# Half-width value matmuls, and softmax sums added on GpSimd, in the second half of an attention stage

## The chip, the cores and the metric

The kernel runs on one core of a Trainium2 chip. The metric is the device time of one execution in microseconds, the median of the runs shown. The engines are TensorE (PE, with its weight loads as PEld), VectorE (DVE), ScalarE (ACT), GpSimd (POOL) and the queue engine SyncE (SP).

## The reference

One layer of a streaming encoder on 1024 tokens of width 1024: a combined projection, multi-head attention beside a convolution branch, a gated merge, and a mixture of experts. The change lies in the attention, eight heads of 64 value columns, queries and keys of 96, and a mask by chunks of 64 tokens:

```python
def one_block(args):
    qi, bi = args
    s = jnp.einsum('bqhd,bkhd->bhqk', qi, k, preferred_element_type=jnp.float32) * scale
    q_chunk = (bi * Q_BLOCK + jnp.arange(Q_BLOCK)) // CHUNK
    mask = key_chunk[None, :] <= q_chunk[:, None]
    s = jnp.where(mask[None, None], s, -jnp.inf)
    p = jax.nn.softmax(s, axis=-1).astype(v.dtype)
    return jnp.einsum('bhqk,bkhd->bqhd', p, v)
```

Its output goes through `w_o_mla` to width 1024 and is merged with the other branch.

## The kernel before, in words

Every engine runs a program written out by hand, and semaphores join them. Attention is cut into 16 **items**: item n is head n % 8 with queries 0 to 511 (n below 8) or 512 to 1023 (n from 8). An item has one **step** for each tile of 128 keys that its queries may see: four in the first half, eight in the second. XALL lists all 96 steps x = (n, k), and XOF[n] is the first step of item n. On the last four key tiles of an item only the queries from that tile on count, so the steps are 512, 384, 256 and 128 columns wide there.

On TensorE a step is (loop over XALL in the tensor block):
- `scores_T(x + 2)`, lines 1765 to 1767: the scores of two steps ahead, keys by queries, as three matmuls of rounded operands (high by high, low by high, high by low), into PSUM bank 4 or 5;
- the extra work of `slots(n, k)`: `max_scores` (L1708), with which the row maxima of item n + 2 are found; transposes of queries (`qT`, L1687) and of maxima (`mT`, L1692); in the first half also projections and transposes of the later tiles;
- `pv(x)`, L1778: the values. It is a full fp32 matmul and runs as two passes. Its stationary operand is 128 columns of `vv`, where a block of 64 ones stands between the values of two heads. So one matmul gives the values of a head in 64 rows of PSUM and the softmax sums, 64 times over, in the other 64. Bank 3 or 6 collects an item (VALUE_BANK).

ACT makes `exps(x + 2)` (L896), which turns scores into probabilities in one of three buffers `pT`. After the last step of an item it copies the sums (L929, `prob_sums`) and the values (L930, `attnT`) out of PSUM. DVE reduces the maxima (L1206), makes the low parts of the queries (L1251), and for each pair of items takes reciprocals of the sums (L1331, four pieces) and multiplies (L1336, `normalise`).

The output of attention (`attnT`) and of the convolution (`cv`) is then split into a high part `aT_hi` (ACT, `split_hi`, L906) and a rest `aT_lo` (DVE, `split_lo`, L1325): four pieces of 128x2048, at step 4 of items 12, 13 and 14 (SPLIT_AT) and after the last item. TensorE then runs `branches`: eight units of 48 matmuls (L1599 to L1601), in each first the convolution's half, then attention's. SP starts the loads of the stage behind attention once the last value step and the normalising of all but the last pair are done.

GpSimd has no work in the last 64 steps; its copies of mask rows for items 8, 9 and 10 are made before them. Later, at L1898, TensorE makes three fp32 matmuls of 64 columns as filling, and at L1911 one of a single column; L1616 is filling of full width.

## Time and profile before

| | |
|---|---|
| median of 3 runs | 1171.35 us (1170.82 to 1171.82) |
| the profiled execution, its own time | 1168.59 us |
| its span | 1166.5 us |
| TensorE busy | 1093.4 us, 94% of the span |
| DVE busy | 849.6 us, 73% |
| ACT busy | 572.9 us, 49% |
| GpSimd busy | 326.3 us, 28% |
| granted TensorE clock, mean | 0.983 of full |
| `pv`, L1778, all 192 passes | 79.5 us, 497 ns each |

A busy time is a union of recorded durations. A recorded matmul lasts from its start to the modelled end of its pipeline, so neighbours overlap, and the distance of two starts says more than a duration. The chain of waits counts each stretch once. The 2.1 us between span and time lie around the program.

### The profile page before, as it was taken

The page shows a single profiled execution, that of the slowest core. Times are in us where ns is not written, and L with a number is a line of the kernel's source. Part 1 is how long each engine was busy: PE and PEld are TensorE (multiplying, and loading weights), DVE is VectorE, ACT ScalarE, POOL GpSimd, SP SyncE. Part 2 cuts the span into 40 slices and gives each one's busy share as a digit, 9 for nine tenths or more (in the row PEclk, how much of TensorE's full clock was granted, in tenths as well). Part 3 has the DMA queues.
Part 4 walks back from the last instruction along what each step waited for, and adds up shares of the span by engine and source line. Part 5 has one row for each costly group of instructions (what it writes and reads, how often), then busy time and mean ns, then how long its engine had stood idle before and what let it go on. Part 6 is the DMA issues. An engine that isn't in the chain of part 4 may idle for free.

```text
span 1166.5 us, 15284 instructions
## 1 busy us (share of the span) xinstructions
PE 1093.4 (94%) x5117; PEld 875.6 (75%) x5117; DVE 849.6 (73%) x1087; ACT 572.9 (49%) x730; POOL 326.3 (28%) x323
## 2 busy tenths in 40 slices
PE   6999999999998887999999999988999999899896
PEld 6988888887665555666688888867888888787684
DVE  5448999996446568666456656576999999797894
ACT  5522112122347654455423222225888888787783
POOL 4010000002075541000000000012576777655653
PEclk9999999999999999999999999997999999999998
DMA  6021122322110001000592254576999999999972
GB/s 245 1 64 37 44 90 90 108 94 93 57 37 18 1 1 37 1 1 1 153 317 72 60 181 181 183 214 213 344 349 315 309 311 311 294 311 305 306 254 51
DMA packets 115459, 176.47 MB, mean 151 GB/s; under 512 B 12331, under 2 KB 62678, under 8 KB 115414
## 3 DMA queue, kind: packets, MB, share of 16 engines
q1 hardware_dynamic: 102614, 150.69, 38.9%
q0 software_dynamic: 10432, 16.81, 6.1%
q10 hardware_dynamic: 2368, 8.41, 1.8%
q8 instruction: 24, 0.39, 0.1%
q14 instruction: 21, 0.17, 0.0%
...
## 4 chain that ended last, share of the span: by engine, by line
PE 46%; DVE 6%; DMA 5%; ACT 3%; issue 1%; ACTq 1%; DVEq 0%; POOL 0%; POOLq 0%; SPq 0%
PE pb L1599 11%; PE pb L1601 11%; PE pb L1600 11%; DMA wed_raw<-in_w_e_down 5%; PE pb L1778 4%; PE pb L1929 2%; PE pb L1841 1%; PE pb L1766 1%; PE pb L1767 1%; PE pb L1765 1%; PE pb L1708 1%; ACT wgu_hi L999 1%; DVE prob_sums L1331 1%; PE pb L1832 1%; PE pb L1915 1%
## 5 line engine op out<-in xcount | busy, mean ns | idle before, releaser
L1524 DVE TENSOR_TENSOR wgu_lo<-wgu_raw,wgu_hi 128x2048 fp32r<-128x2048 f32 x72 | 164.9, 2292 | 33.9 <-ACT wgu_hi L999 31.7
L1149 DVE SCALAR_TENSOR_TENSOR cv<-up,dwc,cv 128x1024 f32<-128x1024 f32 x120 | 154.1, 1284 | 3.7
L1599 PE MATMUL pb<-hT_hi,ws_hi 128*128 128x512 f32 x384 | 155.3, 404 | 1.3 <-ACT lnr L877 1.3
L999 ACT ACTIVATE wgu_hi<-wgu_raw 128x2048 fp32r (+1 forms) x72 | 137.9, 1916 | 27.5 <-issue 11.2
L1601 PE MATMUL pb<-hT_hi,ws_lo 128*128 128x512 f32 x384 | 149.8, 390 | 0.0
L1600 PE MATMUL pb<-hT_lo,ws_hi 128*128 128x512 f32 x384 | 149.7, 390 | 0.0
L1599 PE MATMUL pb<-wgu_hi,hgT_hi 128*128 128x512 f32 x288 | 117.3, 407 | 5.6 <-DVE hgT_lo L1528 5.6
L1601 PE MATMUL pb<-wgu_hi,hgT_lo 128*128 128x512 f32 x288 | 113.3, 393 | 0.0
L1600 PE MATMUL pb<-wgu_lo,hgT_hi 128*128 128x512 f32 x288 | 112.4, 390 | 0.0
L726 POOL DMA_INDIRECT out<-yb,rcol x36 | 71.8, 1995 | 103.5 <-ACT yb L1060 48.8
L618 POOL TENSOR_SCALAR rs<-ss 128x1 f32<-128x1 f32 x16 | 5.3, 334 | 308.2 <-ACT h2T L959 293.1
L1556 DVE TENSOR_TENSOR wed_lo<-wed_raw,wed_hi 128x1024 fp32r<-128x1024 f32 x70 | 82.4, 1219 | 8.1 <-ACT wed_hi L1008 8.1
L1599 PEld LDWEIGHTS pb<-hT_hi,ws_hi 128*128 128x128 f32 x384 | 72.3, 188 | 19.1 <-issue 3.8
L1600 PEld LDWEIGHTS pb<-hT_lo,ws_hi 128*128 128x128 f32 x384 | 72.3, 188 | 16.7 <-issue 1.7
L1601 PEld LDWEIGHTS pb<-hT_hi,ws_lo 128*128 128x128 f32 x384 | 72.2, 188 | 15.2
L1008 ACT ACTIVATE wed_hi<-wed_raw 128x1024 fp32r x70 | 70.4, 1054 | 21.9 <-SPq L536 13.6
L896 ACT ACTIVATE pT<-pb 128x512 f32<-128x512 f32 (+1 forms) x96 | 46.6, 489 | 68.2 <-PE pb L1767 68.0
L1778 PE MATMUL pb<-pT,vv 128*128 128x512 f32 (+1 forms) x192 | 79.5, 497 | 0.0
L798 ACT ACTIVATE ws_hi<-ws_raw 128x1024 fp32r<-128x1024 f32 x32 | 33.8, 1059 | 82.4 <-PE pb L1601 49.9
L850 ACT ACTIVATE gring<-pb,vcol 128x1024 f32<-128x1024 f32 x16 | 17.9, 1118 | 113.5 <-PE pb L1601 113.4
L708 POOL TENSOR_TENSOR icol<-stok,zero_i 128x1 int32<-128x1 int32 x34 | 67.2, 1978 | 17.9 <-PE pb L1929 17.9
L1140 DVE TENSOR_TENSOR ws_lo<-ws_raw,ws_hi 128x1024 fp32r<-128x1024 f32 x32 | 39.1, 1224 | 41.9 <-ACT ws_hi L798 39.7
...
## 6 DMA issues: line engine op xcount, KB each, us to landing
...
```

What stands on the lines that cost most here:

```text
L708: g.tensor_tensor(icol[b][:, :], stok[:, bass.ds(count - 1, 1)], zero_i[:, :], ALU.add).then_inc(ic_ok, 1)
L726: g.indirect_dma_start(out=out[0], out_offset=bass.IndirectOffsetOnAxis(ap=rcol[b][:, 0:1].bitcast(U32), axis=0), in_=yb[b][:, :], in_offs ...
L896: a.activation(pT[:, x % 3, c0:CW], pb[:, 4 + x % 2, c0:CW], ACT.Exp).then_inc(ex_ok, 1)
L999: a.activation(wgu_hi[q % 2][:, :, ks, :], raw, ACT.Copy).then_inc(gu_hi, 1)
L1008: a.activation((end_hi if end else wed_hi)[:, h, :], wed_raw[:, bass.ds((e + (DSLOTS - 1)) % DSLOTS, 1), h, :].rearrange("p o f -> p (o f) ...
L1149: i = v.scalar_tensor_tensor(out=cv[:, c, :], in0=src, scalar=w, in1=cv[:, c, :], op0=ALU.mult, op1=ALU.add)
L1524: v.tensor_tensor(wgu_lo[q % 2][:, :, ks, :], wgu_raw[:, bass.ds((e + (SLOTS - 1)) % SLOTS, 1), :, ks, :].rearrange("p o g k f -> p (o g) ...
L1556: v.tensor_tensor((end_lo if end else wed_lo)[:, h, :], wed_raw[:, bass.ds((e + (DSLOTS - 1)) % DSLOTS, 1), h, :].rearrange("p o f -> p (o ...
L1599: t_.matmul(out, w(0), m(0), start=start, stop=False)
L1600: t_.matmul(out, w(0), m(1), start=False, stop=False)
L1601: return t_.matmul(out, w(1), m(0), start=False, stop=stop)
L1778: t_.matmul(pb[:, VALUE_BANK[n % 2], c0:CW], vv[:, k, h // 2, VD * (h % 2):VD * (h % 2) + 2 * VD], pT[:, x % 3, c0:CW], start=(k == 0), st ...
```

## The change

In the second half of attention (items 8 to 15) the sums no longer come out of the value matmul. GpSimd adds the probabilities of an item's eight key tiles (`add_probs`, seven adds an item, into one of three tiles `probs_added`); one matmul of ones per item, 64 columns wide (`misc("sums")`), sums them over the keys. The value matmuls are 64 columns wide: even key tiles go to one half of the PSUM rows, odd ones to the other, two at a time after every second step. ACT copies one half out, DVE adds the other (`join_values`). There are four buffers `pT` for three, and Exp also waits for the add four steps back.

In the first half (items 0 to 7) the 128 wide matmul becomes two of 64 columns, values and ones, on the same probabilities. `vv` holds values alone, and the memset of ones goes.

The last splits are cut finer: instead of four pieces of 2048 columns, three of 2048, one of 1024 at step 4 of item 15, and two of 512 at the end, of which one needs only pair 3. Semaphores of constants are merged (`pad_ok` and `iota_ok` into `consts`), `one32` becomes `ones_f` with 64 columns.

```diff
+PT = 4
-    vv = place("vv", [P, NTILE, HEADS // 2, 3 * VD], F32, R2 + 32 * K)
+    vv = place("vv", [P, NTILE, HEADS, VD], F32, R2 + 40 * K)
-    pT = place("pT", [P, 3, CW], F32, R2 + 22 * K + 512)
+    pT = place("pT", [P, PT, CW], F32, R2 + 32 * K)
+    acc = [place(f"probs_added{i}", [P, CW], F32, QDO + 2 * K * (i + 1)) for i in range(3)]
...
@@ slots (second half)
+                if n % 2 == 0 and n > HEADS and k == 1:
+                    w.append(("sums", n // 2 - 1))
...
-        SPLIT_AT = ((ITEMS - 4, 4), (ITEMS - 3, 4), (ITEMS - 2, 4))
+        SPLIT_AT = ((ITEMS - 4, 4), (ITEMS - 3, 4), (ITEMS - 2, 4), (ITEMS - 1, 4))
+        def branch_source(c):
+            if c < 2:
+                return cv[:, 2 * c:2 * c + 2, :].rearrange("p c (g t) -> p c g t", g=2)
+            if c == 2:
+                return attnT[:, :, 0:2, :].rearrange("p g c t -> p c g t")
+            return attnT[:, :, 2, :] if c == 3 else attnT[:, c - 4, 3, :]
...
@@ sync
                     sp.wait_ge(pv_ok, len(XALL))
+                    sp.wait_ge(acc_ok, len(XALL) - X1)
...
-                    sp.wait_ge(sp_lo, 4)
+                    sp.wait_ge(sp_lo, 6)
...
@@ gpsimd
-            g.memset(vv[:, :, :, VD:2 * VD], 1.0)
+            def add_probs(n, k):
+                x, to = XOF[n] + k, acc[(n - HEADS) % 3]
+                c = slice(col0(n, k), CW)
+                pool.wait_ge(ex_ok, x + 1)
+                if k == 1:
+                    if n - 3 >= HEADS:
+                        b, made = sums_made((n - 3) // 2)
+                        pool.wait_ge(m_full[b], made)
+                    g.tensor_tensor(to[:, c], pT[:, (x - 1) % PT, c], pT[:, x % PT, c], ALU.add).then_inc(acc_ok, 2)
+                else:
+                    pool.wait_ge(acc_ok, x - X1)
+                    g.tensor_tensor(to[:, c], to[:, c], pT[:, x % PT, c], ALU.add).then_inc(acc_ok, 1)
...
@@ scalar
+                if kind == "sums":
+                    act.wait_ge(att_ok, t - 1)
+                    a.activation(psum_[t % 2][:, :], M, ACT.Copy).then_inc(m_free[b], 1)
+                    return
...
-                if x >= 3:
-                    act.wait_ge(pv_ok, x - 2)
-                a.activation(pT[:, x % 3, c0:CW], pb[:, 4 + x % 2, c0:CW], ACT.Exp).then_inc(ex_ok, 1)
+                if x >= PT:
+                    act.wait_ge(pv_ok, x - PT + 1)
+                if x - PT >= X1:
+                    act.wait_ge(acc_ok, x - PT + 1 - X1)
+                a.activation(pT[:, x % PT, c0:CW], pb[:, 4 + x % 2, c0:CW], ACT.Exp).then_inc(ex_ok, 1)
...
-                    a.activation(attnT[v_rows(h), n // HEADS, h // 2, :], pb[v_rows(h), VALUE_BANK[h % 2], :], ACT.Copy).then_inc(val_ok, 1)
-            split_hi(3)
+                    a.activation(attnT[v_rows(h), n // HEADS, h // 2, :], pb[v_rows(h) if n < HEADS else sum_rows(h), VALUE_BANK[h % 2], :],
+                                 ACT.Copy).then_inc(val_ok, 1)
+            split_hi(4)
+            for kind, t in LAST_SUMS:
+                misc(kind, t)
+            split_hi(5)
...
@@ vector
+            def join_values(n):
+                h = n % HEADS
+                dve.wait_ge(val_ok, n + 1)
+                dve.wait_ge(pv_ok, XOF[n + 1])
+                o = attnT[v_rows(h), 1, h // 2, :]
+                v.tensor_tensor(o, o, pb[v_rows(h), VALUE_BANK[h % 2], :], ALU.add).then_inc(join_ok, 1)
...
+                if m > HEADS and k == 0:
+                    join_values(m - 1)
...
@@ tensor
+                if kind == "sums":
+                    pe.wait_ge(acc_ok, XOF[2 * t + 2] - X1)
+                    for h in range(2):
+                        i = t_.matmul(M[v_rows(h), :], ones_f[:, :], acc[(2 * t + h - HEADS) % 3][:, :], start=True, stop=True)
...
-                t_.matmul(pb[:, VALUE_BANK[n % 2], c0:CW], vv[:, k, h // 2, VD * (h % 2):VD * (h % 2) + 2 * VD], pT[:, x % 3, c0:CW],
-                          start=(k == 0), stop=(k == chunks(n) - 1)).then_inc(pv_ok, 1)
+                if n < HEADS:
+                    t_.matmul(V[v_rows(h), :], vv[:, k, h, :], p, start=(k == 0), stop=(k == chunks(n) - 1))
+                    t_.matmul(V[sum_rows(h), :], ones_f[:, :], p, start=(k == 0), stop=(k == chunks(n) - 1)).then_inc(pv_ok, 1)
+                else:
+                    t_.matmul(V[v_rows(h) if k % 2 else sum_rows(h), :], vv[:, k, h, :], p, start=(k < 2), stop=(k >= chunks(n) - 2)).then_inc(pv_ok, 1)
...
-                pv(x)
+                if n < HEADS:
+                    pv(x)
+                elif k % 2:
+                    pv(x - 1)
+                    pv(x)
...
@@ branches
-                            if first and f == 0 and k % 2 == 0:
-                                pe.wait_ge(sp_lo, 1 + k // 2 + 2 * (1 - br_))
+                            if first and br_ and f == 0 and k % 2 == 0:
+                                pe.wait_ge(sp_lo, 1 + k // 2)
+                            if first and not br_ and (f == 0 and k != 1 or k == 3):
+                                pe.wait_ge(sp_lo, 3 if k == 0 else k + 2 + f)
+                            if first and br_ and (f, k) == (0, 2):
+                                for kind, t in LAST_SUMS:
+                                    misc(kind, t)
```

TensorE in steps 1 to 3 of item 9, before (numbers in names tell buffers apart; the shape is what is written):

```order
L1778 MATMUL pb<-pT,vv 128x512
L1765 MATMUL pb<-qT_hi_73,kT_hi 128x512
L1766 MATMUL pb<-qT_lo_74,kT_hi 128x512
L1767 MATMUL pb<-qT_hi_73,kT_lo 128x512
L1692 MATMUL pb<-ident,nmax_177 108x128
L1708 MATMUL pb<-kT_hi,qT_hi_77 128x512
L1778 MATMUL pb<-pT,vv 128x512
L1765 MATMUL pb<-qT_hi_73,kT_hi 128x384
L1766 MATMUL pb<-qT_lo_74,kT_hi 128x384
L1767 MATMUL pb<-qT_hi_73,kT_lo 128x384
L1708 MATMUL pb<-kT_hi,qT_hi_77 128x256
L1778 MATMUL pb<-pT,vv 128x512
```

and with the change:

```order
L1868 MATMUL pb<-pT,vv 64x512 x2
L1848 MATMUL pb<-qT_hi_73,kT_hi 128x512
L1849 MATMUL pb<-qT_lo_74,kT_hi 128x512
L1850 MATMUL pb<-qT_hi_73,kT_lo 128x512
L1775 MATMUL pb<-ident,nmax_180 108x128
L1791 MATMUL pb<-kT_hi,qT_hi_77 128x512
L1848 MATMUL pb<-qT_hi_73,kT_hi 128x384
L1849 MATMUL pb<-qT_lo_74,kT_hi 128x384
L1850 MATMUL pb<-qT_hi_73,kT_lo 128x384
L1791 MATMUL pb<-kT_hi,qT_hi_77 128x256
L1868 MATMUL pb<-pT,vv 64x512 x2
```

The value matmul stood between any two groups of scores; now two groups follow each other, and then come two half-width matmuls.

TensorE at the end of attention, with the change (L1678 to L1680 are the branch matmuls, L1770 the sums):

```order
L1868 MATMUL pb<-pT,vv 64x384
L1868 MATMUL pb<-pT,vv 64x256
L1868 MATMUL pb<-pT,vv 64x128
L1678 MATMUL pb<-aT_hi,ws_hi 128x512
L1679 MATMUL pb<-aT_lo,ws_hi 128x512
L1680 MATMUL pb<-aT_hi,ws_lo 128x512
L1678 MATMUL pb<-aT_hi,ws_hi 128x512
L1679 MATMUL pb<-aT_lo,ws_hi 128x512
L1680 MATMUL pb<-aT_hi,ws_lo 128x512
L1770 MATMUL pb<-probs_added_135,ones_f 64x512
L1770 MATMUL pb<-probs_added_136,ones_f 64x512
L1678 MATMUL pb<-aT_hi,ws_hi 128x512
```

Before, the branch matmuls followed the last value matmul without a break; now two matmuls of sums stand behind the sixth of them.

DVE from the last split in the loop, before (L1140 splits weights, L1331 takes reciprocals, L1336 normalises):

```order
L1325 TENSOR_TENSOR aT_lo<-attnT,aT_hi 128x2048
L1331 RECIPROCAL prob_sums_133<-prob_sums_133 128x128 x2
L1140 TENSOR_TENSOR ws_lo<-ws_raw,ws_hi 128x1024
L1336 TENSOR_TENSOR attnT<-attnT,prob_sums_133 128x512
L1331 RECIPROCAL prob_sums_134<-prob_sums_134 128x128 x4
L1336 TENSOR_TENSOR attnT<-attnT,prob_sums_134 128x512
L1325 TENSOR_TENSOR aT_lo<-attnT,aT_hi 128x2048
```

and with the change (L1383 splits, L1196 splits weights, L1407 joins, L1393 takes reciprocals, L1400 normalises):

```order
L1407 TENSOR_TENSOR attnT<-attnT,pb 64x512
L1393 RECIPROCAL prob_sums_133<-prob_sums_133 128x128
L1196 TENSOR_TENSOR ws_lo<-ws_raw,ws_hi 128x1024
L1400 TENSOR_TENSOR attnT<-attnT,prob_sums_133 128x512
L1383 TENSOR_TENSOR aT_lo<-attnT,aT_hi 128x1024
L1407 TENSOR_TENSOR attnT<-attnT,pb 64x512
L1383 TENSOR_TENSOR aT_lo<-attnT,aT_hi 128x512
L1393 RECIPROCAL prob_sums_134<-prob_sums_134 128x128 x4
L1400 TENSOR_TENSOR attnT<-attnT,prob_sums_134 128x512
L1383 TENSOR_TENSOR aT_lo<-attnT,aT_hi 128x512
```

Behind the last reciprocals stood a split of 2048 columns; now one of 512, and the others lie ahead of them.

## Rows read from the trace of the kernel before

**Rows 1.** Stretches (us): busy time (count) of each engine, granted clock, DMA share, GB/s
```profile
385.00:472.10 87.10, 70.45 (x322) 49.37 (x322) 60.41 (x105) 44.99 (x90) 28.77 (x37) 0.96 0.04 13
472.10:567.70 95.60, 93.76 (x387) 63.73 (x386) 62.40 (x91) 49.28 (x87) 0.00 (x0) 1.00 0.00 1
```

**Rows 2.** The chain of waits from 472.1 to 567.7 us, shares by line
```profile
by line: PE pb L1778 43.0%; PE pb L1766 11.1%; PE pb L1767 11.1%; PE pb L1765 10.7%; PE pb L1708 9.0%; DVE aT_lo L1325 4.8%; ACT aT_hi L906 3.8%; PE pb L1687 1.8%; DVE nmax L1206 1.0%; DVE prob_sums L1331 0.9%; PE pb L1692 0.8%; ACT pT L896
```

**Rows 3.** Stretches of item 9, item 12, items 14 and 15, columns as in rows 1
```profile
484.60:497.10 12.50, 12.50 (x55) 8.70 (x54) 7.61 (x13) 5.81 (x12) 0.00 (x0) 1.00 0.00 1
522.10:536.00 13.90, 12.89 (x54) 8.54 (x53) 10.81 (x15) 8.50 (x14) 0.00 (x0) 1.00 0.01 1
548.90:567.70 18.80, 18.80 (x74) 12.29 (x73) 9.54 (x10) 12.30 (x21) 0.00 (x0) 1.00 0.00 1
```

**Rows 4.** The chain in order of time: start, us, what
```profile
486.24 0.91 PE pb L1778 x2
...
562.31 0.24 PE pb L1767
562.55 0.86 PE pb L1778 x2
...
566.30 1.36 PE pb L1778 x6
```

**Rows 5.** The chain from 437.3 to 472.1 us by line, and L1778 there
```profile
by line: DVE prob_sums L1331 14.3%; DVE nmax L1206 10.4%; PE pb L1778 9.9%; DVE nmax_a L1206 9.3%; PE pb L1708 8.8%; DVE qT_lo L1251 7.5%; DVE qT_hi L1256 6.0%; issue 4.7%; PE pb L1767 3.8%; PE pb L1766 3.8%; PE pb L1765 3.8%; PE pb L1683 3
...
L1778 PEld LDWEIGHTS pb<-pT,vv x30: 186/190/332, 438.0 to 472.0; 128*128 128x128 f32 x30
```

**Rows 6.** Timeline around L1898: what runs at 780.29, the whole; then its durations
```profile
778.74 1.61 PE L1616 MATMUL pb<-ident 128*128 128x128 f32 x13
...
780.28 0.65 PE L1898 MATMUL pb<-gffb,ident 128*64 128x512 f32 x2
...
780.28 1.93 PE L1898 MATMUL pb<-gffb,ident 128*64 128x512 f32 x6
...
L1898 PE MATMUL pb<-gffb,ident x6: 592/592/643, 780.3 to 781.6; 128*64 128x512 f32 x6
```

**Rows 7.** Timeline of TensorE around L1911: start, us, engine, line, operation
```profile
784.81 0.27 PE L1911 MATMUL pb<-ident,btab 128*1 128x64 f32 x2 [0.51 <-DVE btab L1495]
785.01 0.94 PE L1616 MATMUL pb<-ident 128*128 128x128 f32 x6
```

**Rows 8.** GpSimd and DVE from 327 us; then two lines' durations (min/median/max)
```profile
327.75 2.54 POOL L649 TENSOR_TENSOR qn<-qn,ssh 128x768 f32<-128x768 f32 x1
...
331.32 0.74 POOL L655 TENSOR_TENSOR qn<-qn,rtab 128x256 f32<-128x256 f32 x1
332.14 0.72 POOL L656 TENSOR_TENSOR qn<-qn,tmpr 128x256 f32<-128x256 f32 x1
...
327.73 1.23 DVE L1300 TENSOR_TENSOR cv<-cv,lnr 128x1024 f32<-128x1024 f32 x1
...
L649 POOL TENSOR_TENSOR qn<-qn,ssh x8: 1468/1472/2537, 327.7 to 433.9; 128x768 f32<-128x768 f32 x8
...
L653 POOL TENSOR_TENSOR tmpr<-qn,rtab x8: 457/460/464, 330.4 to 435.5; 128x128 f32<-128x128 f32 x8
```

**Rows 9.** Timeline of DVE at the split in item 12
```profile
530.63 2.29 DVE L1325 TENSOR_TENSOR aT_lo<-cv,aT_hi 128x2048 fp32r<-128x2048 f32 x1 [1.29 <-ACT aT_hi L906]
```

**Rows 10.** The end of attention: the chain, then TensorE's timeline
```profile
567.69 0.60 ACT prob_sums L929
...
571.74 0.70 DVE attnT L1336
572.52 1.93 ACT aT_hi L906
...
578.04 0.43 PE pb L1601
...
576.82 0.80 PE L1599 MATMUL pb<-aT_hi,ws_hi 128*128 128x512 f32 x1 [2.32 <-DVE aT_lo L1325]
```

109 lines of the change are left out of this document (71 added, 38 removed).

## The prediction

> **What bounds the kernel now.** I read the views in this order: the stage table, the chain of waits, the timeline of TensorE, then DVE and GpSimd. The first stretch (385 to 472 us) holds the 32 steps of the first eight items, the second (472 to 567.7) the 64 steps of the last eight [rows 1]. In the second TensorE is busy 93.76 of 95.60 us and GpSimd not at all. The chain agrees: the value matmul, L1778, is 43.0% of it, the three score matmuls 33%, DVE's named parts some 7% [rows 2]. So there a microsecond off TensorE is nearly a microsecond off the kernel, until another engine takes over; an ordinary item takes 12.50 us with TensorE full and DVE at 7.61 [rows 3]. A value matmul of 512 columns takes 0.86 us (0.91 in one step of an item), a score matmul of that width 0.24; the steps of 384, 256 and 128 columns together take 1.36 [rows 4]. An item's values thus cost 4 x 0.86 + 0.91 + 1.36 = 5.71 us. In the first stretch TensorE is busy 70.45 of 87.10 us, and the chain runs mostly over DVE: L1778 is 9.9% of its last 34.8 us, 3.4 us [rows 1, 5].
>
> **Values side by side.** Do two matmuls of 64 columns run together? The trace shows it once: L1898 makes three, on rows 0 to 63, 64 to 127, 0 to 63, of two passes each [rows 6]. At 780.29 two instructions are running, and all six take 1.93 us. The last lasts 0.592, so it starts 1.34 us after the first, and the third matmul began one pass (0.43) before that, at 0.91. So two of 64 columns take 0.91 us, where a single one of 128 takes 0.86.
> The turn between full width and half width also shows. L1616 runs 13 in 1.61 us, the last lasting 0.28: 0.11 apart. L1898 starts at 780.28 where the next would have at 780.19: 0.09 for the turn in, and 0.05 is already in the 0.91. For the turn back the nearest row is L1911, one column wide: its second instruction starts at 784.86, streams 64 columns (0.053 at 0.427 us for 512) and full width starts at 785.01, 0.10 later; the six there are 0.13 apart, not 0.11, which makes up to 0.20 in all [rows 7]. I take 0.15. A visit to half width therefore costs 0.05 + 0.09 + 0.15 = 0.29 us over its streaming; the bounds are 0 (the load of weights hidden as in L1778) and 0.5 (both turns at twice the row).
> Second half, per item: four visits instead of eight matmuls. Three at 0.91 + 0.24 = 1.15, and the narrow one, 256 columns beside 128, at 0.43 + 0.29 = 0.72: 4.17 us against 5.71. Saved 1.54 an item, **12.3 us** over eight.
>
> **Sums.** The two matmuls of ones on the added probabilities stand right before a value pair, in its mode, so they cost 0.91 without turns: three times in the loop, **2.7 us**. The fourth lies in the first branch unit with turns of its own, 1.15 us.
>
> **First half.** The 128 wide matmul becomes V and ones of 64 columns each, for the same columns: nothing is gained, and each of 32 visits pays 0.29, 9.3 us of TensorE. How much reaches the end? An item's 1280 columns, in two passes of 0.427 us per 512, take 2.1 us, 0.53 a visit; the last 34.8 us hold 15 visits, 8.0 us of such work, and the chain has 3.4 of it: 0.43 [rows 5]. So **+4.0 us**; at most 0.81 of it (TensorE's busy share there), 7.5, and nothing if the turns are hidden.
>
> **GpSimd.** 56 adds are new. A two-input operation takes 0.46 us at 128 columns and 0.725 at 256 [rows 8]: 2.1 ns a column, so 1.26 at 512, 0.99 at 384. An item's seven cost 4 x 1.26 + 0.99 + 0.73 + 0.46 = 7.2, and with 0.08 between two (331.32 + 0.74 to 332.14) 7.8 us. TensorE's item becomes 12.50 - 1.54 + 0.34 = 11.3 us, so GpSimd is hidden in six items. But the first L649 took 2.54 us and not 1.47: beside it DVE ran a 1.23 us operation with two inputs in SBUF [rows 8]. So GpSimd stands still for about 0.87 of such a DVE operation. Items 14 and 15 are short (18.80 us together, less 3.1: 15.7 [rows 3]) and hold 6.6 us of those: aT_lo 2.29 and a half of it, ws_lo twice 1.2, the normalising 0.7. GpSimd needs 15.6 + 5.7 = 21.3 us there, and Exp waits for the add four steps back. Three adds may be late without harm, 4 us; about 1.6 is left, and the last sums make TensorE wait for the last adds: **+2.5 us**, between 0 and 6.
> The Trainium skill (GPSIMD Engine Reference, section 3.1's table) states 4497 ns for an add of 2048 columns of fp32. By that, an estimate, 512 columns would take 1.12 us and this term would fall to about 1.5. The trace's narrow rows lie higher, and I keep them.
>
> **DVE.** Per item one join of 64x512 is added (about 0.6, as ACT's copies of that shape); DVE goes from about 8.2 to 8.8 of 11.3 us, hidden. The reciprocals and the normalising keep their number. DVE's cover is gone where it is blocked: in item 12 it waits 1.29 us for aT_hi and then makes aT_lo for 2.29 [rows 9], and that item takes 13.90 [rows 3]. TensorE may be two score pieces ahead; with shorter steps that is less time, about 0.5 us lost in each of items 12 and 13: **+1.0 us**. ACT loses eight copies and gains four; no waits. The removed memset and the merged semaphores lie far from the chain: 0.
>
> **The end of attention.** Now after the last value matmul (566.30 + 1.36 = 567.66 [rows 4]) come a copy of 0.60, 3.4 us of reciprocals (568.3 to 571.74), the product 0.70, aT_hi 1.93 and aT_lo 2.29 [rows 9, 10]; TensorE, out of work, idles 2.32 us and then finds the clock halved: some six matmuls 0.43 instead of 0.23 apart, 1.2 us [rows 10]. After: six conv matmuls 1.4, sums 1.15, copy 0.6, reciprocals 3.4, product 0.7, hi and lo of a quarter tile 0.6 + 0.7, handovers 0.6: ready at 9.2 us. TensorE first needs it after 45 matmuls at 0.23 and the sums, 11.5 us. The idle and slow clock go, -3.5, sums +1.15: **-2.35 us**. Late next would be the last adds, priced above. Nothing behind is changed, so the gain is carried to the end.
>
> **Sum**: -12.3 + 2.7 + 4.0 + 2.5 + 1.0 - 2.35 = -4.45 us. The profiled execution took 1168.59 us, so 1164.1; the median of the runs is 1171.35, 2.8 above it, and less 4.45 that is 1166.9. I say **1167.0**.
>
> **Rivals.**
> 1. *Turns hidden.* If weights load ahead across the turn, each visit costs 0.29 less: second half -9.3, first half -4.0, DVE costs 1 more. -17 us, 1154. For it: the cost of a turn back rests on one pair of rows. Against: the late start at 780.28. Chance 0.16.
> 2. *The first half pays for the second (slower).* Turns at 0.5 instead of 0.29, and the 32 visits of the first eight items on the path by 0.81: there 32 x 0.5 x 0.81 = 13.0, and 32 x 0.21 = 6.7 less saved in the second. -12.3 + 6.7 + 2.7 + 13.0 + 2.5 + 1.0 - 2.0 = +11.6, 1183. With the share at 0.43 it decides from a visit cost of about 0.4. For it: in the first half each item's steps are short, with transposes and DVE around. Chance 0.13.
> 3. *GpSimd becomes the engine that sets the pace.* If each add slowed by 2.54/1.47, an item's adds take 13.0 us, more than the 12.50 of now: +4 to +9 in the loop, +4.0 in the first half, and the tail waits: +14, 1185. It decides from 1.75 us for an add of 512. For it: rows 8. Against: the median L649 took 1.47, though DVE worked beside most of them, and most DVE operations here read PSUM or have one input. Chance 0.08. The Trainium skill (GPSIMD Engine Reference, Key points) names contention with DVE instructions of two SBUF inputs; by that rule, the trace agrees.
> 4. *They don't run side by side.* With passes strictly in order (first, then its second with the other's first, then the last) a pair is three passes, 1.28 us: the second half saves nothing, sums and first half cost more, about +13, 1184; fully one after the other, 1197. Against: two started at 780.28, not one; but there both read one tile, here the second half's two read different ones. Chance 0.06. The Trainium skill (TensorE: Matmul & The Clock Gate, Part 3) has matmuls starting in program order; by that rule it would be the three passes.
>
> **Numbers.** The forecast has 0.57, between 1160 and 1172, of which 0.12 lies within 0.2% (2.3 us, about what a measurement can tell from no change). Faster: 0.45 + 0.16 = 0.61. Same: 0.12, and 0.04 from mild forms of the rivals: 0.16. Slower: 0.23. The range goes from rival 1 to near rivals 2 and 3: 1154 to 1178, which leaves out under 0.2.
>
> **What would show it.** Right: starts of a value pair together and 0.43 later again; 0.2 to 0.35 us more between score matmuls than streaming; items 9 to 11 at 11.1 to 11.5 us instead of 12.50; the first stretch 3 to 5 us longer; adds of 512 at 1.2 to 1.3 us, stretched beside aT_lo; no idle before L1599's successor at the end of attention, but one before the last sums. Wrong: ordinary items at 10 us (turns hidden) or over 12; ACT's Exp waiting for GpSimd in items 9 to 11; four starts 0.43 apart; the first stretch unchanged or 8 us longer.

## Result and profile after

| | before | after |
|---|---|---|
| median | 1170.82 us of 5 runs | 1179.65 us of 5 runs (1176.76 to 1181.46) |
| profiled execution: time, span | 1168.59, 1166.5 us | 1179.65, 1177.8 us |
| TensorE, GpSimd busy | 94%, 28% | 94% (1105.2 us), 33% (390.4 us) |
| granted clock, mean | 0.983 | 0.978 |

The changed kernel is slower: 1.0093 times the time of before, 95% interval 1.0073 to 1.0114. A second set of 10 runs gave 1.0061 [1.0042, 1.0079]. The forecast was 1167.0, with up to 1178 in the range. Five executions of the experiments below took 1373 to 6100 us and are in no ratio.

I compare the profiled executions at the first value matmul of an item and at the end of the last. Item 0 starts at 385.31 before and 385.01 after, item 8 at 471.96 and 480.14, the last value matmul ends at 567.65 and 574.73, the last matmul of the branches at 658.79 and 667.83. So the change loses 8.2 us in the first eight items, wins 1.1 in the last eight, and loses 2.0 behind them. With the pairs, the first value matmul of item 8 comes one step later than before, and this moves some 0.7 to 0.9 us from the second stretch into the first. The first score matmul of item 8's third step is the same work in both kernels: it starts at 469.78 before and 477.26 after. From there to the end of the last value matmul it is 97.87 before and 97.47 after, so the loop of the last eight items wins 0.4 us. The last 2.3 of the spans' 11.3 arise in stages that the change doesn't touch, where the two executions had their halvings of the clock at different places.

The two stretches of attention after the change (columns as in [rows 1], then items 8, 9 and 12 and 14 with 15 as in [rows 3]):

```profile
385.00:480.10 95.10, 84.01 (x386) 45.45 (x385) 61.63 (x106) 45.28 (x89) 30.02 (x38) 0.93 0.04 12
480.10:574.70 94.60, 88.69 (x396) 48.00 (x394) 70.19 (x99) 47.81 (x82) 62.42 (x53) 0.98 0.00 1
480.10:491.80 11.70, 11.60 (x57) 6.67 (x55) 8.04 (x14) 5.61 (x11) 7.42 (x8) 1.00 0.00 1
491.80:504.80 13.00, 11.66 (x56) 6.64 (x55) 10.01 (x16) 4.99 (x10) 7.21 (x8) 1.00 0.01 2
531.20:543.70 12.50, 11.45 (x55) 6.58 (x51) 10.14 (x15) 6.99 (x11) 8.30 (x8) 1.00 0.00 0
558.20:574.70 16.50, 15.87 (x72) 7.61 (x68) 12.02 (x11) 11.43 (x18) 12.58 (x10) 0.98 0.00 0
```

In the last eight items TensorE's busy time fell by 5.1 us and the stretch by 1.1. An even item takes 11.64 us and not 12.48; an odd one takes 13.0 and 0.91 for the sums. In item 9 DVE is busy 10.01 us where it had 7.61 [rows 3]; 0.67 of that is the new join of values, some 1.2 are two operations that take longer (below), and the rest belongs to the next item, because the window is 0.5 us longer. The clock column shows 0.93 and 0.98 where before it showed 0.96 and 1.00.

The pair itself, in TensorE's timeline of the changed kernel (start, us, engine, line, operation):

```profile
485.10 0.41 PE L1791 MATMUL pb<-kT_hi,qT_hi 104*128 104x384 f32 x1
485.44 1.07 PE L1868 MATMUL pb<-pT,vv 128*64 128x512 f32 x4
486.44 0.50 PE L1848 MATMUL pb<-qT_hi,kT_hi 108*128 108x512 f32 x1
486.78 0.40 PE L1849 MATMUL pb<-qT_lo,kT_hi 96*128 96x512 f32 x1
...
488.63 0.40 PE L1791 MATMUL pb<-kT_hi,qT_hi 104*128 104x512 f32 x1
488.96 0.65 PE L1868 MATMUL pb<-pT,vv 128*64 128x256 f32 x4
489.54 0.50 PE L1848 MATMUL pb<-qT_hi,kT_hi 108*128 108x512 f32 x1
489.88 0.39 PE L1849 MATMUL pb<-qT_lo,kT_hi 96*128 96x512 f32 x1
```

Four passes, of 512 columns beside 384, take 1.00 us until the next matmul, so two do run side by side. The 1.00 is 0.14 over the 0.86 of a single matmul, and the first score matmul behind it takes 0.34 and not 0.24, 0.10 more. For the turn in, the matmul in front is compared with its like: L1791 with 384 columns takes 0.34 us until the pair begins, and score matmuls of that width elsewhere in the item 0.17 to 0.18, so some 0.17 for the turn. This visit costs 0.17 + 0.14 + 0.10 = 0.41 us over its streaming. It is the dearest of the four. At the other one shown, behind 512 columns, the turn in is 0.33 less the 0.23 to 0.24 of a score matmul, 0.10; the four passes take 0.58 where 256 columns stream in 0.43, 0.15 more; and the same 0.10 follows: 0.35. Over item 8 the visits cost 0.37, 0.34, 0.41 and 0.35, on average 0.37. I had 0.29. Why the turn in is longer behind 384 columns the rows don't say.

The item gives more: 12.48 - 5.71 + 3.01 of streaming (three pairs of 0.86, one of 0.43) + 4 visits = 11.62 makes 0.46 for a visit. The difference is not a cost of visits. Most of it is a wait for DVE at the item's end:

```profile
490.78 0.62 DVE L1262 TENSOR_REDUCE nmax<-pb 128x1 f32<-128x512 f32 x1
...
491.06 0.40 PE L1850 MATMUL pb<-qT_hi,kT_lo 96*128 96x512 f32 x1
...
491.56 0.30 PE L1791 MATMUL pb<-kT_hi,qT_hi 104*128 104x128 f32 x1
```

L1791 starts 0.50 us behind L1850 and not 0.24. Its PSUM bank comes free when DVE's reduce ends at 491.40, and it starts 0.15 behind that; it is so in items 8 and 10 of three kernels (this one, e2 and e3, which has no adds). So TensorE waits 0.26 us for DVE in an even item; before, L1708 stood 0.24 behind the same matmul.

What holds up the odd items is seen in item 9. The chain of waits there (start, us, what) leaves TensorE for DVE:

```profile
488.66 0.75 DVE qT_lo L1309
...
491.44 1.08 DVE nmax L1266
...
493.15 0.67 DVE attnT L1407
493.82 0.87 DVE prob_sums L1393
...
495.01 1.28 DVE attnT L1400
...
496.32 0.70 DVE qT_hi L1314
```

The timelines of GpSimd, DVE and TensorE at the same place, put together:

```profile
491.22 2.69 POOL L726 TENSOR_TENSOR probs_added<-probs_added,pT 128x512 f32<-128x512 f32 x2 [0.36 <-ACT pT L943]
491.44 1.07 DVE L1266 TENSOR_TENSOR nmax<-nmax,nmax_a 128x4 f32<-128x4 f32 x1
...
494.48 1.26 POOL L726 TENSOR_TENSOR probs_added<-probs_added,pT 128x512 f32<-128x512 f32 x1 [0.56 <-ACT pT L943]
494.93 1.36 DVE L1400 TENSOR_TENSOR attnT<-attnT,prob_sums 128x512 f32<-128x512 f32 x1
495.15 0.35 PE L1791 MATMUL pb<-kT_hi,qT_hi 104*128 104x256 f32 x1 [0.52 <-DVE nmax L1262]
...
497.88 0.47 PE L1791 MATMUL pb<-kT_hi,qT_hi 104*128 104x512 f32 x1 [0.82 <-DVE nmax_a L1262]
```

Two lines' durations (count, then ns min/median/max, first and last start, forms):

```profile
L726 POOL TENSOR_TENSOR probs_added<-probs_added,pT x48: 456/1267/2404, 479.6 to 577.5; 128x512 f32<-128x512 f32 x24, 128x384 f32<-128x384 f32 x8, 128x256 f32<-128x256 f32 x8, 128x128 f32<-128x128 f32 x8
L1266 DVE TENSOR_TENSOR nmax<-nmax,nmax_a x8: 161/336/1067, 465.4 to 554.6; 128x4 f32<-128x4 f32 x8
```

The join of four maxima, L1266, takes 1.07 us while an add runs, against 0.16 at best, and ends at 492.51, when the add that began before it ends (492.49); the product L1400 takes 1.36 (0.685 at best). Both have two inputs in SBUF. DVE falls behind, and TensorE waits 0.52 and 0.82 us for maxima. I had priced GpSimd standing still for DVE; here DVE stands still for GpSimd.

The end of attention in TensorE's timeline, and the first loads behind it (SP's queue):

```profile
575.92 0.39 PE L1680 MATMUL pb<-aT_hi,ws_lo 128*128 128x512 f32 x1
578.13 1.08 PE L1770 MATMUL pb<-probs_added,ones_f 128*64 128x512 f32 x4 [1.82 <-POOL probs_added L726]
579.14 0.69 PE L1678 MATMUL pb<-aT_hi,ws_hi 128*128 128x512 f32 x1
...
580.06 0.63 PE L1680 MATMUL pb<-aT_hi,ws_lo 128*128 128x512 f32 x1
580.49 0.63 PE L1678 MATMUL pb<-aT_hi,ws_hi 128*128 128x512 f32 x1
...
613.09 0.50 PE L1678 MATMUL pb<-aT_hi,ws_hi 128*128 128x512 f32 x1 [0.79 <-DVE ws_lo L1196]
...
578.14 4.67 SPq L511 DMA_DIRECT2D gates<-gates_kept  x4
```

The idle 2.32 us of [rows 10] is gone. In its place TensorE waits 1.82 us for the last add, works for 1.01 on the sums, and finds the clock halved (starts 0.43 apart) as before. SP's loads begin at 578.14, 3.41 us behind the last value matmul (before: 567.80, 0.15 behind), and 35 us later TensorE waits 0.79 for weights.

### The profile page after: what moved, and what is told of

Read it like the earlier page. It is cut to its first block, busy times and chain, and to the rows that moved or that the text cites. A ratio compares the mean times of both kernels' runs of the same rounds, so it can differ in the third digit from the quotient of the medians.

```text
span 1177.8 us, 15583 instructions
## 1 busy us (share of the span) xinstructions
PE 1105.2 (94%) x5197; PEld 856.8 (73%) x5197; DVE 858.4 (73%) x1097; ACT 570.8 (48%) x728; POOL 390.4 (33%) x378
## 4 chain that ended last, share of the span: by engine, by line
PE 38%; DMA 10%; DVE 6%; ACT 2%; SPq 2%; issue 2%; POOL 1%; ACTq 0%; DVEq 0%; POOLq 0%
PE pb L1678 9%; PE pb L1680 9%; DMA wed_raw<-in_w_e_down 9%; PE pb L1679 9%; PE pb L2025 2%; SPq L511 2%; PE pb L1868 1%; PE pb L1848 1%; PE pb L1937 1%; PE pb L1791 1%; PE pb L1850 1%; PE pb L1849 1%; POOL probs_added L726 1%; DVE prob_sums L1393 1%; PE pb L1928 1%
## 5 line engine op out<-in xcount | busy, mean ns | idle before, releaser
L1678 PE MATMUL pb<-hT_hi,ws_hi 128*128 128x512 f32 x384 | 155.3, 404 | 1.3 <-ACT lnr L922 1.3
L1680 PE MATMUL pb<-hT_hi,ws_lo 128*128 128x512 f32 x384 | 149.7, 390 | 0.0
L1678 PE MATMUL pb<-wgu_hi,hgT_hi 128*128 128x512 f32 x288 | 116.8, 406 | 7.8 <-DVE hgT_lo L1607 7.4
L1680 PE MATMUL pb<-wgu_hi,hgT_lo 128*128 128x512 f32 x288 | 113.1, 393 | 0.0
L1678 PEld LDWEIGHTS pb<-hT_hi,ws_hi 128*128 128x128 f32 x384 | 72.3, 188 | 19.1 <-issue 3.8
L1680 PEld LDWEIGHTS pb<-hT_hi,ws_lo 128*128 128x128 f32 x384 | 72.2, 188 | 15.0
L1196 DVE TENSOR_TENSOR ws_lo<-ws_raw,ws_hi 128x1024 fp32r<-128x1024 f32 x32 | 39.3, 1230 | 46.2 <-ACT ws_hi L840 45.4
## 6 DMA issues: line engine op xcount, KB each, us to landing
wout<-in_w_out SPq DMA_DIRECT2D x1, 4096.0 KB, 14.8
```

The source lines that it names most:

```text
L1196: v.tensor_tensor(ws[1][:, u % 2, :, :], ws_raw[:, u % 2, :, :], ws[0][:, u % 2, :, :].bitcast(F32), ALU.subtract).then_inc(u_lo, 1)
L1678: t_.matmul(out, w(0), m(0), start=start, stop=False)
L1680: return t_.matmul(out, w(1), m(0), start=False, stop=stop)
```

## The experiments

All ratios are to the kernel before, run on the same chip. In the kernels with pairs in the second half (all but before, e1, e7 and e10) "second" begins one step later, and in e6, e9 and e11 three, which is why they have no entry. Compared with those four, 0.7 to 0.9 us more belong to their "second", and except in e4 that much less to their "first". "First" is from item 0's first value matmul to item 8's (in e4 from the second step of each), "second" from there to the end of the last value matmul, of the profiled execution.

| run | ratio [95%] | first | second | mean granted clock of the runs |
|---|---|---|---|---|
| before | 1 | 86.65 | 95.69 | 0.980 to 0.982 |
| changed kernel | 1.0093 [1.0073, 1.0114] | 95.13 | 94.59 | 0.976 |
| the same again | 1.0061 [1.0042, 1.0079] | 97.64 | 94.55 | 0.978 |
| e1 first half alone | 1.0043 [1.0021, 1.0064] | 96.80 | 95.72 | 0.980 |
| e2 first half undone | 1.0012 [0.9989, 1.0035] | 87.55 | 92.97 | 0.980 |
| e3 adds left out | 0.9998 [0.9976, 1.0019] | 99.12 | 90.87 | 0.976 |
| e4 first half paired | 1.0025 [1.0006, 1.0044] | 89.55 | 94.60 | 0.980 |
| e5 DVE steps moved | 0.9998 [0.9977, 1.0020] | 89.98 | 94.89 | 0.979 |
| e6 visits of four | 0.9996 [0.9975, 1.0017] | | | 0.977 |
| e7 one per visit | 1184.98 us, one run | 89.51 | 115.46 | 0.984 |
| e8 DVE steps spread | 0.9961 [0.9938, 0.9983] | 90.43 | 88.96 | 0.980 |
| e9 spread, and four | 0.9948 [0.9927, 0.9970] | | | 0.982 |
| e10 before, aT_lo spread | 0.9971 [0.9949, 0.9993] | 89.20 | 93.68 | 0.981 |
| e12 weights first | 1.0074 [1.0048, 1.0100] | 94.71 | 94.62 | 0.977 |
| e11 e9, weights first | 0.9957 [0.9941, 0.9974] | | | 0.981 |

### e1: the first half alone

```diff
-                t_.matmul(pb[:, VALUE_BANK[n % 2], c0:CW], vv[:, k, h // 2, VD * (h % 2):VD * (h % 2) + 2 * VD], pT[:, x % 3, c0:CW],
-                          start=(k == 0), stop=(k == chunks(n) - 1)).then_inc(pv_ok, 1)
...
+                if n < HEADS:
+                    t_.matmul(V[v_rows(h), :], vv[:, k, h // 2, 2 * VD * (h % 2):2 * VD * (h % 2) + VD], p, start=(k == 0), stop=(k == chunks(n) - 1))
+                    t_.matmul(V[sum_rows(h), :], vv[:, k, h // 2, VD:2 * VD], p, start=(k == 0), stop=(k == chunks(n) - 1)).then_inc(pv_ok, 1)
...
```

> The kernel before with one part of the change: in the first eight items the value matmul is two of 64 columns (V and ones side by side); the second half is as before. Theory A (each visit to half width costs about 0.42 us, as two score matmuls beside a visit show it in the changed kernel, and over half of the 32 lies on the path): +6 to +8 us against before, first value matmul of the second half some 7 us later than before's 472. Rival B (0.29 a visit with a share of 0.43, as I predicted; the rest of the lateness comes from other parts of the change, as the moved V copies or four buffers for pT): +3 to +5. Rival C (turns are hidden there): within 1 us of before.

+0.43%, 5.0 us with an interval of 2.5 to 7.5: A and B both lie in it, C is out. The stretches (columns as in [rows 1]):

```profile
381.80:478.60 96.80, 85.74 (x383) 45.31 (x382) 61.03 (x105) 45.05 (x89) 27.90 (x35) 0.90 0.04 11
478.60:574.30 95.70, 93.85 (x387) 63.82 (x386) 62.39 (x91) 49.26 (x86) 0.00 (x0) 1.00 0.00 1
```

The second stretch is that of before to 0.03 us. The first is 10.1 longer (10.15 by first visits), but at a clock of 0.90 where before had 0.96: 9.7 us of lost clock against 3.5. If all of that reached the end, 4 us are left for the turns; it may have been less than all, and then they are more. Direct from the trace: set beside the same step before, each of the four widths of a visit costs 0.34 us of TensorE, 32 visits 11 us. Of these 5.0 reach the end, a share of 0.46 (by the interval 0.23 to 0.68) where I had 0.43.

### e2: the first half undone

```diff
-    vv = place("vv", [P, NTILE, HEADS, VD], F32, R2 + 40 * K)
+    vv = place("vv", [P, NTILE, HEADS // 2, 3 * VD], F32, R2 + 32 * K)
...
+            g.memset(vv[:, :, :, VD:2 * VD], 1.0)
...
-                    t_.matmul(V[v_rows(h), :], vv[:, k, h, :], p, start=(k == 0), stop=(k == chunks(n) - 1))
-                    t_.matmul(V[sum_rows(h), :], ones_f[:, :], p, start=(k == 0), stop=(k == chunks(n) - 1)).then_inc(pv_ok, 1)
+                    t_.matmul(V, vv[:, k, h // 2, VD * (h % 2):VD * (h % 2) + 2 * VD], p, start=(k == 0), stop=(k == chunks(n) - 1)).then_inc(pv_ok, 1)
...
```

(pT's four buffers lie elsewhere; the fourth waits until the gates are stored.)

> The changed kernel with the first half as it was: one matmul of 128 columns on V beside a block of ones. The second half keeps the pairs, sums and adds. Theory A: 6.5 to 7.5 us less than the changed kernel, ratio to before about 1.002 to 1.004, and the second half still takes as long as before's (gain eaten in the loop). Rival B (the first half's turns cost 4, the rest is the start of the second half): 4 us less, ratio 1.006. Rival D (a later start of the second half moves its collisions, so the gain there grows when the first half is short): 10 us or more less, ratio under 1.000.

1.0012, under A's 1.002 to 1.004, whose values lie in the interval; D's "under 1.000" is not shown. So everything in the change but its first half comes to about nothing, where I had forecast -8.45 us. Item by item, e2 less before: -0.84, +1.41, -0.89, +1.41, -1.44, +0.30, -0.84, -1.83 for items 8 to 15, -2.72 in all; item 15 is counted one step shorter there, and from item 8's third step on the second half takes 96.02 us for 97.87, 1.85 less. Theory A had it as long as before. The pairs win 0.86 in items 8 and 10 and the odd items 9 and 11 give back more.

### e3: the adds left out

```diff
-            for n_ in range(HEADS, ITEMS):
-                for k in range(1, chunks(n_)):
-                    add_probs(n_, k)
...
-                        i = t_.matmul(M[v_rows(h), :], ones_f[:, :], acc[(2 * t + h - HEADS) % 3][:, :], start=True, stop=True)
+                        i = t_.matmul(M[v_rows(h), :], ones_f[:, :], own_tile[0][:, :, :].rearrange("p i t -> p (i t)"), start=True, stop=True)
```

> The changed kernel without the 56 adds on GpSimd and the waits on them; the sums' matmuls read a tile of constants in their place, so the outputs' softmax sums are not computed. Left out: the addition of the probabilities. Theory E (adds and DVE operations with two inputs in SBUF hold each other up in odd items, and the last adds come late at the end of attention): items 9 and 11 go from 13.9 to about 12.3 us, the wait of 1.82 us before the last sums and the slow clock behind it go; 5 to 8 us less than the changed kernel in all. Rival F (odd items are long because the second-half turns and sums cost TensorE more; the adds are hidden): under 2 us less, only the wait at the end goes.

Items 9 and 11 take 12.31 and 12.30 us, and 7 to 11 us go in all, where theory E had 5 to 8. The durations of the two DVE lines that had stretched:

```profile
L1260 DVE TENSOR_TENSOR nmax<-nmax,nmax_a x8: 163/164/455, 468.1 to 553.0; 128x4 f32<-128x4 f32 x8
L1394 DVE TENSOR_TENSOR attnT<-attnT,prob_sums x8: 681/684/693, 425.2 to 579.2; 128x512 f32<-128x512 f32 x8
```

Their longest fall from 1.07 to 0.46 and from 1.76 to 0.69 us. The 0.46 stands at 479.18, ahead of item 8, beside a cast on GpSimd (479.01 to 479.62) and ends with it; the six behind it take 0.16 to 0.17. Theory E holds; F is out. The stretches:

```profile
382.60:481.70 99.10, 88.38 (x388) 47.51 (x387) 61.71 (x106) 45.36 (x89) 28.36 (x36) 0.88 0.04 11
481.70:572.50 90.80, 87.92 (x395) 48.02 (x394) 65.51 (x99) 47.76 (x82) 0.00 (x0) 0.98 0.00 1
```

The wait of 1.82 us for the sums goes too, and no halving follows it. Of the odd item's 13.90, 1.6 us are the meeting of DVE and GpSimd, and 12.31 - 11.60 = 0.7 the sums. The first stretch, whose code is that of the changed kernel, is 4 us longer here at a clock of 0.88: how often the clock is halved differs between executions. In item 13 TensorE waits 1.37 us for DVE without any adds, and the clock is halved behind it, as in the changed kernel.

### e4: the first half paired

```diff
-                if n < HEADS:
-                    pv(x)
-                elif k % 2:
+                if k % 2:
                     pv(x - 1)
                     pv(x)
```

> The changed kernel, but the first half too multiplies the values of two steps in one visit to half width: 16 visits instead of 32, the same matmuls. Theory A (visits cost, 0.42 us each, a bit over half on the path): 3 to 4 us less than the changed kernel, ratio 1.006. Rival G (64 column work itself or the moved layout costs, not the turns): no gain, within 1 us of the changed kernel. Rival H (later values hold up Exp or the copies at an item's end): 1 to 3 us more.

1.0025 against 1.0061 and 1.0093: 4 to 8 us less for 16 visits less, so A, not G or H. It is more than A's 3 to 4: at 0.34 us each the 16 visits are 5.4 us of TensorE, and at e1's share half of that would reach the end. The clock of 0.980 for 0.976 and 0.978 goes the same way; how the rest comes about isn't shown.

### The changed kernel again, and e5 to e7

> The changed kernel once more, on the chip of the three that follow: ratio 1.006 to 1.011. Its profile tells how far stretches of halved clock differ between two executions of one program: if the clock falls at other places than in the first profile (385 to 391, 448 to 453, 470 to 473, 554 to 559), the place of a single dip is chance and the lateness of 7.3 us at the start of the second half is partly chance too; if at the same places, it belongs to the kernel.

This profile runs 2.1 us ahead of the first at item 8. Counted in steps of the work, the halvings at the first items, at the end of the first stretch (470 in the first profile), in item 13 (555) and behind the last sums (578) are there again; the one at 449 is not, and two others are (396 to 399, 434 to 437). So most belong to the kernel and some to the execution.

e5 moves two DVE steps of e2:

```diff
-                        v.tensor_tensor(m, m, nmax_a[:, :], ALU.min).then_inc(mxc_ok, 1)
+                        v.tensor_reduce(out=m, in_=nmax_a[:, :, :], axis=AX.X, op=ALU.min).then_inc(mxc_ok, 1)
...
-                if m % 2 and m >= 3 and k == m // HEADS:
+                if m % 2 and m >= 3 and k == (6 if HEADS < m < ITEMS - 1 else m // HEADS):
```

> The changed kernel with the first half undone (as in the run of that name) and two DVE steps changed: the two columns of maxima are joined by a reduce of one tile (one input in SBUF, not two), and the normalising of items 9, 11 and 13 comes at step 6, when GpSimd waits for Exp, not at step 1. Theory E (adds and DVE operations with two inputs in SBUF hold each other up): items 9 and 11 go from 13.90 to 12.3 to 12.6 us, the reduce takes some 0.2 us in place of 1.07; 2.5 to 4 us less than the run with the first half undone, ratio to before 0.998 to 0.999. Rival F (DVE has simply too much to do in odd items): items 9 and 11 stay above 13.4.

Half a miss: items 9 and 11 take 13.30 and 13.28 us, the ratio 0.9998 says nothing either way beside e2's. The timelines of DVE and TensorE:

```profile
485.64 0.16 DVE L1272 TENSOR_REDUCE nmax<-nmax_a 128x4 f32<-128x8 f32 x1
...
495.67 1.72 DVE L1406 TENSOR_TENSOR attnT<-attnT,prob_sums 128x512 f32<-128x512 f32 x1
...
498.14 0.30 PE L1797 MATMUL pb<-kT_hi,qT_hi 104*128 104x128 f32 x1 [0.97 <-DVE nmax_a L1268]
```

With one input in SBUF the join takes 0.16 us under a running add (485.42 to 486.68), where with two inputs it took 1.07. But the product, issued behind qT_lo, met the next item's adds and took 1.72.

e6 adds visits of four steps (seven buffers for pT, the last sums six matmuls later):

```diff
-                elif k % 2:
-                    pv(x - 1)
-                    pv(x)
+                elif k % 4 == 3:
+                    for back in (3, 2, 1, 0):
+                        pv(x - back)
```

> The run with the DVE steps moved, and besides: in the second half the values of four steps are multiplied in one visit to half width (16 visits instead of 32; pT has seven buffers there), and the last sums come six conv matmuls later. Theory A (a visit costs 0.45 us): even items 11.6 go to 10.7, odd ones to 11.4, 6 to 7 us less in the loop; the wait of 1.82 us before the last sums goes or shrinks to 0.5; ratio to before 0.992 to 0.994. Rival G (not the visits cost but the 64 column matmuls): items stay at 11.6. Rival H (GpSimd with 7.8 us of adds and its stalls, or DVE, is then the bound): items at 11.2 or more, a gain under 3 us.

Items 8 and 9 take 11.15 and 12.04 us: G is out, and H holds in part, for TensorE now waits 0.33 us in each for a maximum. A visit with two pairs costs no more than one with a single pair. The narrower in item 8 takes 1.43 us from its first start (482.90) to the next matmul (484.33) for 1.29 of streaming, 0.14 over it; with 0.10 ahead and 0.10 behind, that is some 0.35. In items 12 and 13 TensorE waits 1.75 us for DVE in each (to 531.41 and 546.71), and the clock is halved at 532 and from 545.7 to 552.5, the second time from within the wait. These two items take 15.30 and 16.31 us, and the gain of the others is lost there.

e7 is e2 with `pv(x)` at every step, one matmul of 64 columns per visit:

> The changed kernel with the first half undone, and in the second half one value matmul of 64 columns per visit, so that none runs beside another: eight visits an item. Theory A (side by side halves the stream of 5.7 us an item, a visit costs 0.45 us over it): a visit of 512 columns 0.86 + 0.45 = 1.3 us, an item 12.5 + 8 x 0.4 = 15.7 us, +35 us for the second half. If turns cost 0.29, an item is 14.8. If pairs did not run side by side (each of the two streams in full), an item would be only 4 x 0.45 = 1.8 longer than the changed kernel's, 13.4.

TensorE's timeline of one such visit:

```profile
485.60 1.07 PE L1873 MATMUL pb<-pT,vv 128*64 128x512 f32 x2
486.60 0.50 PE L1854 MATMUL pb<-qT_hi,kT_hi 108*128 108x512 f32 x1
486.94 0.40 PE L1855 MATMUL pb<-qT_lo,kT_hi 96*128 96x512 f32 x1
```

A single one takes the same 1.00 us as the pair did: the second one costs nothing on top, which rules rival 4 out. Items without sums take 15.11 and 15.15 us, so a visit with one matmul costs (15.13 - 12.48) / 8 = 0.33. Theory A's 0.45 would have made it 15.7, the forecast's 0.29 made it 14.8. The second stretch is 19.8 us longer than before's, and not 35. No wait for DVE stands in these items, and so the item's price agrees with the single visit's: 0.33 to 0.35 with one matmul (e7), with a pair (changed kernel, e1) and with two pairs (e6), up to 0.41 behind 384 columns.

### e8, e9, e10: DVE's steps spread

e8 takes e5, with the product at step 5 (behind the item's maxima, ahead of qT_lo), the last sums later, and:

```diff
-                v.tensor_tensor(branch_part(aT[1], c), branch_source(c), branch_part(aT[0], c).bitcast(F32), ALU.subtract).then_inc(sp_lo, 1)
+                i = v.tensor_tensor(branch_part(aT[1], c)[:, j], branch_source(c)[:, j], branch_part(aT[0], c)[:, j].bitcast(F32), ALU.subtract)
+                if half != 0:
+                    i.then_inc(sp_lo, 1)
...
+                for half in range(2):
+                    if (m, k - 2 * half) in SPLIT_AT[:-1]:
+                        split_lo(SPLIT_AT.index((m, k - 2 * half)), half)
```

> The changed kernel with the first half undone and DVE's work laid around GpSimd's: maxima joined by a reduce, the normalising of items 9, 11 and 13 at step 5 (at step 6 it met the next item's adds and took 1.72 us), each aT_lo of 2.29 us in items 12, 13 and 14 in two halves two steps apart, and the last sums six conv matmuls later. Theory E (what the second half loses beside its turns are DVE operations that meet GpSimd's adds or come in one long piece): items 9 and 11 at 12.3 us (13.90 with only the first half undone), the waits of 1.05 and 1.25 us in items 12 and 13 under 0.5, the wait of 1.82 us before the last sums under 0.5; 5 to 7 us less than the run with the first half undone, ratio 0.994 to 0.997. Rival I (the clock takes it back: TensorE's shorter items leave it idle elsewhere and it is halved more often): items as in theory E, but the mean granted clock 0.977 or less and a ratio of 0.998 or more.

Items 9 and 11 take 12.11 and 12.10 us, the second stretch 88.96, 4.0 less than e2's; the ratio fits theory E and the clock of 0.980 speaks against I. A miss is item 12, where the wait stayed (1.03 us), and behind attention a longer wait for weights appears (TensorE's timeline):

```profile
534.86 0.30 PE L1803 MATMUL pb<-kT_hi,qT_hi 104*128 104x128 f32 x1 [1.03 <-DVE nmax_a L1268]
...
567.32 1.08 PE L1782 MATMUL pb<-probs_added,ones_f 128*64 128x512 f32 x4 [0.47 <-POOL probs_added L728]
...
601.41 0.50 PE L1690 MATMUL pb<-aT_hi,ws_hi 128*128 128x512 f32 x1 [2.86 <-DVE ws_lo L1202]
```

e9 is e8 with e6's visits of four:

> The same, and visits of four steps in the second half with seven buffers for pT. Theory A and E: 16 visits less at about 0.4 us where DVE doesn't wait: another 3 to 6 us less, ratio 0.990 to 0.994. Rival H (DVE is the bound at 11.1 us an item): even items stay at 11.15, 1 to 3 us less than the run with the DVE steps spread alone. Rival I: the clock falls more often, ratio above 0.996.

Item 8 takes 11.14 us, with a wait of 0.34 for a maximum, as H has it; 0.9948 lies between the two. It can't be told from e8.

e10 is the kernel before with the halves of aT_lo as in e8:

> The kernel before, with only the two halves of each aT_lo two steps apart in items 12, 13 and 14: what of the last two's gain has nothing to do with the values side by side. Item 12 took 13.97 us there and item 13 12.88 against 12.48 of the others. Theory E: 1 to 2 us less than before, ratio 0.998 to 1.000. If the half operations move the waits instead, no change.

Items 12 and 13 take 12.90 and 11.87 us (13.97 and 12.88), the second stretch 2.0 less; the ratio of 0.9971, 3.4 us, is more than the 1 to 2 of theory E, but has 0.998 in its interval. So of the 5 us that e8 wins over the kernel before, this step has a good part alone, and e8's and e9's intervals overlap with e10's. That the values side by side add anything to it isn't shown by the times, only by the second stretch: from item 8's third step on it is 91.87 us in e8 against 95.86 in e10, 4.0 less.

### e12, e11: weights first

```diff
-                if c >= 2:
-                    sp.wait_ge(u_hi, u - 1)
...
+                for c_ in (1, 2, 3) if c == 1 else () if c in (2, 3) else (c,):
+                    u = IN_UNITS + c_
+                    if c_ >= 2:
+                        sp.wait_ge(u_hi, u - 1)
```

> The changed kernel with one thing moved: the weights of branch units 2 and 3 are loaded before the gates, while the DMA engines are idle, since they need not wait for the last add; the gates still wait for it. In the changed kernel the first load after attention starts 3.41 us behind the last value matmul (574.73 to 578.14), before 0.15 us. Theory K (what the end of attention costs more is this wait of SP and the full DMA engines behind it, so weights come late): the wait of 0.79 us for ws_lo goes, the branches end 1 to 3 us earlier counted from the last value matmul (93.1 now), ratio to before 1.003 to 1.006. Rival L (the gates are then what comes late, or later stages take it back): no change, ratio 1.006 to 1.009.

> The run with the DVE steps spread and visits of four, with the same move of the loads. There TensorE waited 2.88 us for ws_lo. Theory K: this wait goes, from the last value matmul to the end of the branches 89 to 90 us instead of 92.25, ratio to before 0.991 to 0.993. Rival L: the gates' products on DVE come late in turn and TensorE waits for a free bank; no gain, ratio 0.995.

From the last value matmul to the end of the branches: 91.99 us in e12 (93.10 in the changed kernel), 88.53 in e11 (92.25 in e9), and in both no wait for ws_lo is left. K holds for the place. Of e11's 3.7 us some 0.9 only moved: ahead of the last value matmul TensorE waits 1.22 us for ACT there and 0.31 in e9. The whole doesn't show the gain: e11's ratio lies in e9's interval, e12's in that of the changed kernel.

## Why the prediction was wrong

| term | forecast | the runs |
|---|---|---|
| loop, eight items of pairs | -12.3 | -6.9 (8 x 0.86, items 8 and 10 of e2) |
| sums in the loop | +2.7 | +2.1 (3 x 0.7, e3) |
| first half | +4.0 | +5.0, 2.5 to 7.5 (e1) |
| GpSimd | +2.5, in items 14 and 15 | +3.2, in items 9 and 11 (e3) |
| DVE, items 12 and 13 | +1.0 | 0 (e2: -1.14 for the two, of which pairs and sums make -1.02) |
| end of attention | -2.35 | +2.0 |
| clock | not in the sum | 0.002 to 0.005 lower |

**The step that failed first is the loop's 1.54 us an item**, from a visit at 0.29 us = 0.05 + 0.09 + 0.15 and TensorE full throughout. The item won 0.86. Of the 0.68 that are missing, 0.32 are the four visits: 4.49 us and not 4.17. The turn in came out at 0.09 to 0.10 in three of them and at 0.17 in the fourth. What was mis-sized is the turn back: 0.14 over the single matmul and 0.10 behind it make 0.24, and I had 0.05 + 0.15. The row of L1911 gave up to 0.20 for the turn and I took 0.15. Another 0.26 is a term that I put at nothing: with shorter steps TensorE waits for DVE's maxima in even items too, where I had called DVE hidden. The last 0.10 I can't place. Over eight items it is 5.4 us. Rival 2's threshold, "from a visit cost of about 0.4", is close to the 0.37 measured, and I gave it 0.13.

**First half.** The term was sound: 0.34 us a visit for 0.29, and 0.46 of it at the end for 0.43, within an interval that would allow half as much or half as much again.

**GpSimd.** The add of 512 took 1.27 us (1.26 forecast), and an item's adds fit in. But I let only GpSimd stand still. DVE's operations with two inputs in SBUF are held as well, until the add ends, which weighs most on the shortest: 0.16 became 1.07 us. So it hit the items that I called hidden, wherever DVE was on TensorE's path; the rule of the Trainium skill that I named beside rival 3 (GPSIMD Engine Reference, Key points) was the warning, and I had let it act in one direction only; here the runs agree with it in both. In items 14 and 15 what I expected didn't come in the loop; the lateness showed as the 1.82 us before the last sums.

**The end of attention** is the second step that failed: -2.35 forecast, +2.0 measured, 4.4 us apart. I had the last adds priced and not TensorE's wait for them here, and nothing for the loads. The idle 2.32 us went. The sums cost 1.01 (1.15 forecast with both turns), the last add 1.82, weights 0.79: +1.3 of the +2.0. The slow clock that I had dropped came back behind the new wait. And I had passed over the queue in front of all loads: SP now waits for the last add, 3.3 us in which no transfer runs, ahead of 40 us at a full DMA share. e12 and e11 show that this cost 1.1 us in the changed kernel and some 2.8 to 3.7 in e9.

**The clock** was in no term. Over four sets of 17 to 35 runs of the kernel before, one microsecond more of lost clock (one less the granted clock, times the span) went with 0.4 to 0.7 us more time. The changed kernel loses 2.6 and 5.9 us more of it in its two sets than before, worth some 1 to 4 us of the 7 to 11 by which it is slower by the two ratios; the other terms, as the runs show them, add up to +5.4. Where it falls in the second half of the changed kernel (stretches, columns as in [rows 1]):

```profile
552.00:554.00 2.00, 0.74 (x5) 0.38 (x5) 1.94 (x4) 0.60 (x1) 2.00 (x2) 1.00 0.00 0
554.00:556.00 2.00, 2.00 (x10) 1.20 (x6) 1.44 (x3) 1.19 (x2) 0.32 (x1) 0.85 0.00 0
556.00:558.00 2.00, 2.00 (x6) 0.53 (x6) 0.00 (x0) 0.60 (x1) 1.81 (x2) 0.50 0.00 0
558.00:560.00 2.00, 2.00 (x8) 0.72 (x5) 0.00 (x1) 1.54 (x2) 0.72 (x1) 0.80 0.00 0
```

TensorE waited 1.25 us for DVE (busy 1.94 of 2.00 us), and behind it ran at the lower level for 3.4 us. In both profiles of the changed kernel, in e4 and in e12 the halving came there; in e2 the same wait was followed by none. Items 13 and 14 take 24.43 us with it and 22.83 without (e2): 1.6 us. Before, no wait of that length stood in the loop (the longest is 0.83). Why one wait is followed by a halving and another isn't stays open, and so does whether the 1 to 4 us are the clock's own doing; no run held the clock alone apart.

**Side by side** was right: the pair costs what one costs. In e1, where the two have lines of their own, both start at 455.35 and again at 455.83, so the three passes of rival 4 don't come. Rival 2's number was the nearest, 1183 for 1179.65, but by luck: its first half would cost 13.0 us and cost 5.0; what filled the gap was GpSimd's hold on DVE, which is rival 3's mechanism in the other direction, the end of attention and the clock.
